# A decoder step on eight cores: every second product behind the memory keys, and all of the up projection, in two paired parts

## What was changed

Odd blocks of `out`, `cq`, `co` and `down`, and all of `up`, are now split: ScalarE and VectorE split the weight tiles, and also the activations (`cats`, `hgs`, `ops`, `gps`); TensorE runs a paired job for them. `gate` and the even blocks stay plain. PSUM then holds two halves, so the taker adds them. A split tile needs two slots' room, so the late tiles before the feed-forward part now have 3 pairs and 4 raw slots, and the feed-forward part 5 pairs and 8 raw slots. `hidden_T` moves to another buffer, the load order of the late tiles is changed, and the weights are split ahead by fewer jobs.

```diff
+def is_split(kind, i):
+    if kind in ("out", "cq", "co"):
+        return i % 2 == 1
+    return kind == "up" or kind == "down" and i[0] % 2 == 1 or kind not in LATE_KINDS
...
-EARLY_SLOTS, MEM_SLOTS, PLAIN_SLOTS = 4, 4, 8
-SLOTS = EARLY_SLOTS + MEM_SLOTS + PLAIN_SLOTS + 2 * MEM_SLOTS + 1
+EARLY_SLOTS, MEM_SLOTS = 4, 4
+LATE_PAIRS, LATE_RAWS, EXTRA_RAWS = (8, 9, 10), (11, 12), (13, 14)
+OVER_MEM = (15, 16, 17, 18)
+SLOTS = 20
...
-                  ([t for t in PLAIN if t not in FFN], _plain_slots[0:PLAIN_SLOTS]), (FFN, _plain_slots[PLAIN_SLOTS:] + _plain_slots[0:PLAIN_SLOTS]),
+                  ([t for t in LATE if t in SPLIT and t not in FFN], LATE_PAIRS), ([t for t in LATE if t not in SPLIT and t not in FFN], LATE_RAWS + EXTRA_RAWS),
+                  ([t for t in FFN if t in SPLIT], (4, 5) + LATE_PAIRS), ([t for t in FFN if t not in SPLIT], OVER_MEM + LATE_RAWS + EXTRA_RAWS),
...
+        def split_job(pe, n, x):
+            bank_start(pe, n)
+            b, k = bank_of(n), 0
+            last = sum(tile_words(t) for t in JOBS[n]["tiles"]) // P - 1
+            for t in JOBS[n]["tiles"]:
+                pe.wait_ge(w_split[LOW_BY[t][0]], LOW_BY[t][1])
+                for i in range(tile_words(t) // P):
+                    nc.tensor.matmul(PS[:, b, 0:2 * NO].rearrange("p (a t) -> p a t", a=2), view(t, 0, KB, P)[:, i], x[:, k],
+                                     start=(k == 0), stop=False, skip_group_check=True)
+                    mm = nc.tensor.matmul(PS[:, b, 0:NO], view(t, 1, KB, P)[:, i], x[:, k, 0], start=False, stop=(k == last), skip_group_check=True)
+                    k += 1
+            mm.then_inc(job_done, 1)
...
@@ residual_take
+            if is_split(JOBS[n]["kind"], (j, 0) if JOBS[n]["kind"] == "down" else j):
+                chains["dve"](nc.vector.tensor_tensor(hres[:, j, :], PS[:, bank_of(n), NO:2 * NO], before[:, j, :], ALU.add))
+                before = hres
             nc.vector.tensor_tensor(hres[:, j, :], PS[:, bank_of(n), 0:NO], before[:, j, :], ALU.add).then_inc(taken["dve"], 1)
...
@@ h_gain (ScalarE), and h_low (VectorE)
+            if kind != "down":
+                nc.scalar.activation(hgs[:, j, 0], hres[:, j, :], ACT.Copy, scale=PAR[:, gain + j:gain + j + 1]).then_inc(p_high, 1)
...
+            nc.vector.scalar_tensor_tensor(out=hgs[:, j, 1], in0=hres[:, j, :], scalar=PAR[:, gain + j:gain + j + 1],
+                                           in1=hgs[:, j, 0].bitcast(F32), op0=ALU.mult, op1=ALU.subtract).then_inc(p_low, 1)
...
@@ ffn_take (cq_take alike)
+            if part:
+                halves(dve, n, NO)
+                src = tmp[:, 0:NO]
...
@@ cross_take_sample (cross_take alike): one more copy on ScalarE ahead of the old one
+            nc.scalar.activation(ops[:, :, 0, OWN:].rearrange("p (g d) t -> p d g t", d=2), src, ACT.Copy).then_inc(p_high, 1)
             nc.scalar.activation(op[:, :, OWN:].rearrange("p (g d) t -> p d g t", d=2), src, ACT.Copy).then_inc(x_made, 1)
...
@@ hidden parts
+            nc.scalar.activation(gps[:, f, 0], gp[:, f, :], ACT.Copy).then_inc(p_high, 1)
...
+            nc.vector.tensor_tensor(gps[:, f, 1], gp[:, f, :], gps[:, f, 0].bitcast(F32), ALU.subtract).then_inc(p_low, 1)
...
@@ upto(): how far ahead of a late job the weights are split
-            return t + 6
+            if kind in ("out", "cq", "co") and i == KB - 1:
+                return t + 2
+            if kind == "down":
+                return t + 2 if is_split(kind, (i, 0)) else t + 5
+            return t + (3 if act else 2)
```

More of the change, by code:

```diff
@@ L108 @@
 FIRST_LATE = TILES.index(("memk", 0))
[L109 to L112, removed]
-EARLY_SLOTS, MEM_SLOTS, PLAIN_SLOTS = 4, 4, 8
-SLOTS = EARLY_SLOTS + MEM_SLOTS + PLAIN_SLOTS + 2 * MEM_SLOTS + 1
+LATE_KINDS = ("out", "cq", "co", "gate", "up", "down")
+def is_split(kind, i):
+    if kind in ("out", "cq", "co"):
+        return i % 2 == 1
+    return kind == "up" or kind == "down" and i[0] % 2 == 1 or kind not in LATE_KINDS
+SPLIT = [t for t, tile in enumerate(TILES) if is_split(*tile)]
+MEM = [t for t, (kind, _) in enumerate(TILES) if kind in ("memk", "memv")]
+LATE = [t for t, (kind, _) in enumerate(TILES) if kind in LATE_KINDS]
+FFN = [t for t in LATE if TILES[t][0] in ("gate", "up", "down")]
+EARLY_SLOTS, MEM_SLOTS = 4, 4
+LATE_PAIRS, LATE_RAWS, EXTRA_RAWS = (8, 9, 10), (11, 12), (13, 14)
+OVER_MEM = (15, 16, 17, 18)
+SLOTS = 20
 FIRST_JOBS = 6
@@ L141 @@
     LOW_BY[_t] = (_by, _low[_by])
-FFN = [t for t in PLAIN if TILES[t][0] in ("gate", "up", "down")]
-_plain_slots = list(range(EARLY_SLOTS + MEM_SLOTS, SLOTS - 1))
 FIRST_MK, FIRST_MV = TILES.index(("mk", 0)), TILES.index(("mv", 0))
@@ L162, in load_order @@
 def load_order():
[L164 to L167, removed]
+    late = [*(("memk", i) for i in range(5)), ("out", 0), ("out", 1), ("out", 2), ("memv", 0), ("memk", 5), ("out", 3), ("memk", 6), ("memk", 7),
+            ("out", 5), ("memv", 1), ("memv", 2), ("out", 4), ("memv", 3), ("out", 6), *(("memv", i) for i in range(4, 8))]
     late = [TILES.index(x) for x in late]
@@ L238, in slot @@
                 return sb(f"w_{name}{s}", "ring", [TILE], s * 2 * TILE + off, dt)
-            if s < EARLY_SLOTS + MEM_SLOTS:
+            if s < EARLY_SLOTS + MEM_SLOTS + len(LATE_PAIRS):
                 return sb(f"w_{name}{s}", "x", [TILE], (s - EARLY_SLOTS) * 2 * TILE + off, dt)
@@ L242, in slot @@
                 return sb(f"w_{name}{s}", "bias", [TILE], off, dt)
-            return sb(f"w_{name}{s}", "x", [TILE], (s - EARLY_SLOTS + MEM_SLOTS) % (2 * MEM_SLOTS + PLAIN_SLOTS) * TILE, dt)
-        SPLIT_SLOTS = [s for s in range(SLOTS) if s < EARLY_SLOTS + MEM_SLOTS or s == SLOTS - 1]
+            where, at = {11: ("x", 14 * TILE), 12: ("x", 15 * TILE), 13: ("v", 3 * TILE), 14: ("mk", 7 * KB * NO), 15: ("x", 4 * TILE),
+                         16: ("x", 5 * TILE), 17: ("x", 6 * TILE), 18: ("x", 7 * TILE)}[s]
+            return sb(f"w_{name}{s}", where, [TILE], at, dt)
+        SPLIT_SLOTS = [s for s in range(SLOTS) if s < EARLY_SLOTS + MEM_SLOTS + len(LATE_PAIRS) or s == SLOTS - 1]
         w_raw = [slot("raw", s, F32) for s in range(SLOTS)]
@@ L297, in weights_load @@
                 sp.wait_ge(so_turned, 1)
+            elif s in EXTRA_RAWS:
+                sp.wait_ge(job_done, JOBS_OF["memk"][6] + 1)
             elif t in FFN:
@@ L313, in split_high @@
                 else:
-                    nc.scalar.activation(w_hi[s][:, :], w_raw[s][:, :], ACT.Copy).then_inc(w_high, 1)
+                    n = tile_words(t)
+                    nc.scalar.activation(w_hi[s][:, 0:n], w_raw[s][:, 0:n], ACT.Copy).then_inc(w_high, 1)
                 count["high"] += 1
@@ L324, in low_part @@
                 return
-            op(w_lo[s][:, :], w_raw[s][:, :], w_hi[s][:, :].bitcast(F32), ALU.subtract).then_inc(w_split[LOW_BY[t][0]], 1)
+            n = tile_words(t)
+            op(w_lo[s][:, 0:n], w_raw[s][:, 0:n], w_hi[s][:, 0:n].bitcast(F32), ALU.subtract).then_inc(w_split[LOW_BY[t][0]], 1)
         def split_low(dve, upto):
@@ L338, in bank_of, with bank_start @@
             return BANK_OF[n]
-        def job_start(pe, n):
+        def bank_start(pe, n):
             before = BEFORE_IN_BANK[n]
@@ L345, in job_start @@
                 pe.wait_ge(taken[who], c)
+        def job_start(pe, n):
+            bank_start(pe, n)
             for t in JOBS[n]["tiles"]:
@@ L398, in narrow_job @@
             mm.then_inc(job_done, 1)
+        def split_job(pe, n, x):
+            bank_start(pe, n)
+            b, k = bank_of(n), 0
[8 more added lines that the diff above has]
+            mm.then_inc(job_done, 1)
         def plain_job(pe, n, x, ready=lambda k: None):
-            job_start(pe, n)
+            bank_start(pe, n)
             b, k = bank_of(n), 0
@@ L1392, in build @@
         nrb = sb("norm_rows_2", "rb", [5, NO])
-        gp = sb("hidden_T", "k", [FB, NO])
+        gp = sb("hidden_T", "logit", [FB, NO])
+        cats, ops, hgs, gps = (sb(n, w, [m, 2, NO], at, F32R) for n, w, m, at in (
+            ("cat_parts", "v", KB, 0), ("cross_parts", "v", KB, 0), ("gained_parts", "mk", KB, 5 * W8), ("hidden_parts", "k", FB, 0)))
+        PARTS_AT = {("cat", 0): 1, ("cat", 1): 2, **{("out", j): 3 + j for j in range(KB)}, **{("cross", i): KB + 3 + i for i in range(3)},
+                    **{("co", j): KB + 6 + j for j in range(KB)}, **{("hidden", f): 2 * KB + 6 + f for f in range(FB)}}
+        p_high, p_low = sem("parts_high"), sem("parts_low")
         silu_g, hid = sb("silu_gate", "pt", [2, NO]), sb("up_part", "pt", [2, NO], 2 * NO)
@@ L1429, in cat_scale, with cat_high, cat_low @@
                     .then_inc(cat_made, 1)
+        def cat_high(act, part):
+            act.wait_ge(cat_made, NP * (part + 1))
+            nc.scalar.activation(cats[:, NP * part:NP * (part + 1), 0], cat_src(part)[:, :, :], ACT.Copy).then_inc(p_high, 1)
+        def cat_low(dve, part):
+            r = slice(NP * part, NP * (part + 1))
```

(77 more changed lines are left out.)

## The computation

```python
# prompt and sample alike; h: (T, 1024), D_FF = 22 * 128
h1 = x + concat([rmsnorm(att, g_attn_out), rmsnorm(ml, g_mlstm_out)]) @ w_out      # "out"
q  = rmsnorm(h1, g_cross) @ w_cq                                                    # "cq"
o  = softmax(q @ mem_k.T / 16) @ mem_v          # mem_k, mem_v = rmsnorm(mem) @ w_ck, w_cv
h2 = h1 + o @ w_co                                                                  # "co"
hn = rmsnorm(h2, g_ffn)
h  = h2 + (silu(hn @ w_gate) * (hn @ w_up)) @ w_down                                # "gate", "up", "down"
y  = rmsnorm(h, g_final)
```

## The kernel as it stood

| | |
|---|---|
| time, median of 3 runs | 528.71 us (528.11 to 528.93) |
| profiled execution | 528.63 us, span 526.8 us |
| PE busy | 514.3 us (98%) |
| PEld busy (weight loads) | 494.6 us (94%) |
| DVE busy | 215.1 us (41%) |
| ACT busy | 184.2 us (35%) |
| POOL busy | 64.6 us (12%) |
| chain that ended last | PE 86%, issue 4%, DMA 4%, DVE 3%, ACT 2% |
| granted clock, cores | 0.992 to 0.995 |

### Profiler output for the unedited kernel

One profiled execution on the slowest core, in us unless ns is written; L12 is line 12 of the kernel. 1 busy time (PEld: TensorE's weight loads), 2 busy tenths in 40 slices (PEclk: granted clock), 3 DMA queues, 4 the chain that ended last, 5 costly groups with the idle time before them and its releaser, 6 DMA issues.

```text
span 526.8 us, 10005 instructions; the slowest of 8 cores (523.9 to 526.8 us)
## 1 busy us (share of the span) xinstructions
PE 514.3 (98%) x4266; PEld 494.6 (94%) x4266; DVE 215.1 (41%) x427; ACT 184.2 (35%) x314; POOL 64.6 (12%) x127
## 2 busy tenths in 40 slices
PE   9999999999999999999999999999999999999994
PEld 8899999999999999887999999998899999999994
DVE  2958945020558578632565662143011222221000
ACT  4995132121345344624563354243224000001002
POOL 0034060000330224100000001302030000000211
PEclk9999999999999999998999999999999999999998
DMA  8832285020646373943006996995299999997601
GB/s 210 284 114 64 73 137 127 1 80 5 191 120 145 104 262 97 351 179 121 1 1 204 310 298 179 311 343 153 62 287 339 337 319 321 284 261 217 222 1 42
DMA packets 29292, 94.27 MB, mean 179 GB/s; under 512 B 6200, under 2 KB 6488, under 8 KB 29248
## 3 DMA queue, kind: packets, MB, share of 16 engines
q1 hardware_dynamic: 22640, 76.00, 45.8%
q0 software_dynamic: 6608, 17.64, 12.7%
HBM read 87.73 MB, written 5.86 MB: 178 GB/s over the span
## 4 chain that ended last, share of the span: by engine, by line
PE 86%; issue 4%; DMA 4%; DVE 3%; ACT 2%; POOL 0%; SPq 0%; DVEq 0%; POOLq 0%; ACTq 0%
PE psum L410 30%; PE psum L431 20%; PE psum L356 14%; PE psum L1363 5%; DMA w_raw<-in_weights 4%; PE psum L394 2%; PE psum L424 2%; PE psum L1142 1%; PE psum L813 1%; PE psum L396 1%; PE psum L834 1%; PE psum L1123 1%; PE psum L830 1%; PE psum L1599 1%; PE psum L972 1%
## 5 line engine op out<-in xcount | busy, mean ns | idle before, releaser
L356 PE MATMUL psum<-x_parts,w_hi 128*128 128x384 f32 (+1 forms) x432 | 98.5, 323 | 1.9 <-DVE w_lo L325 0.8
L410 PE MATMUL psum<-gained,w_raw 128*128 128x136 f32 x832 | 97.2, 279 | 0.0
L410 PEld LDWEIGHTS psum<-gained,w_raw 128*128 128x128 f32 x832 | 96.8, 190 | 0.1
L431 PE MATMUL psum<-w_hi,x_parts 128*128 128x256 f32 x512 | 93.0, 284 | 0.4 <-ACT v_rows L628 0.4
L431 PEld LDWEIGHTS psum<-w_hi,x_parts 128*128 128x128 f32 x512 | 79.2, 191 | 1.6 <-issue 0.8
L356 PEld LDWEIGHTS psum<-x_parts,w_hi 128*128 128x128 f32 x432 | 73.2, 188 | 3.4 <-DVE w_lo L325 1.1
L431 PE MATMUL psum<-w_lo,x_parts 128*128 128x256 f32 x256 | 71.8, 281 | 0.0
L314 ACT ACTIVATE w_hi<-w_raw 128x1024 fp32r<-128x1024 f32 x44 | 45.7, 1053 | 64.5 <-DMA w_raw<-in_weights 64.3
L325 DVE TENSOR_TENSOR w_lo<-w_raw,w_hi 128x1024 fp32r<-128x1024 f32 x44 | 55.1, 1254 | 25.1 <-ACT w_hi L314 24.8
L356 PE MATMUL psum<-x_parts,w_lo 128*128 128x384 f32 (+1 forms) x192 | 61.4, 320 | 0.0
L431 PEld LDWEIGHTS psum<-w_lo,x_parts 128*128 128x128 f32 x256 | 48.9, 191 | 0.0
(11 more groups left out here) (344 smaller groups left out, 735.0 us busy)
## 6 DMA issues: line engine op xcount, KB each, us to landing
w_raw<-in_weights SPq DMA_DIRECT2D x129, 512.0 KB, 6.9
x_raw<-in_xT SPq DMA_DIRECT2D x8, 516.0 KB, 11.5
w_raw<-in_weights SPq DMA_DIRECT2D x8, 384.0 KB, 5.0
bias_far<-in_prompt_bias POOLq DMA_DIRECT2D x16, 191.8 KB, 7.7
out_kT_s<-k_T POOLq DMA_DIRECT2D x1, 2064.0 KB, 16.4
k_T<-in_win_kT POOLq DMA_DIRECT2D x1, 2048.0 KB, 11.5
v_rows<-in_win_v POOLq DMA_DIRECT2D x1, 2048.0 KB, 13.9
out_v_s<-v_rows POOLq DMA_DIRECT2D x1, 2048.0 KB, 9.6
```

The costliest lines, as they stand in the source:

```text
L356: mm = nc.tensor.matmul(PS[:, b, 0:c.stop - c.start], view(t, w, KB, P)[:, k], xhl[:, k, part, c], start=(k == 0 and w == 0 and part == 0) ...
L410: mm = nc.tensor.matmul(PS[:, b, 0:NO], w_raw[s][:, i * P:(i + 1) * P], x(k), start=(k == 0), stop=(k == last))
L431: mm = nc.tensor.matmul(PS[:, b, 0:2 * P], lhs(k, part, jb["part"]), view(t, w, 4, 2 * P)[:, i], start=(k == 0 and w == 0 and part == 0), ...
```

## Timing with the edit

Slower: a run takes 2.8% more time than it did.

| | before | after |
|---|---|---|
| time, median of 10 runs | 528.78 us | 543.5 us |
| ratio, 95% interval | | 1.0283 (1.0268 to 1.0298), 15.0 us more |
| profiled execution | 528.63 us, span 526.8 us | 542.19 us, span 540.4 us |
| DVE busy | 215.1 us | 294.6 us |
| ACT busy | 184.2 us | 238.5 us |

What follows compares the result with a forecast made beforehand. TensorE was taken to bound the changed stretch. Jobs +1.0 us, the copy before co 0.35, the end 0.4 and small gaps 0.3 were summed to +2.0 us: 530.7 us, within 527.0 to 536.0.

Steps and rivals of the forecast that it cites:

- fewer slots and a shorter lead may open small gaps, 0.3 us: TensorE's late jobs: fewer slots and splitting ahead by fewer jobs may leave small gaps between jobs, 0.3 us.
- VectorE is mostly idle, 58 us of added work over 190: VectorE: 46 more tiles to split at 1.25 us, 58 us, spread over some 190 us in which it is mostly idle.
- a split tile comes late from its three pair slots, 2 to 5 us: Late split tiles: three pair slots deliver one late, since ScalarE and VectorE work in order; some 2 to 5 us slower.
- the order on VectorE: ScalarE and VectorE work in order, named where a split tile comes late; no separate size given.
- The price of the jobs: TensorE's jobs: a plain block 0.231 us, a paired one 0.237 after its first; 34 of 38 changed jobs come out even.
- small term: Changed jobs on TensorE: four down jobs lose about 0.1 us each, or all 360 blocks 2 us; taken as +1.0 us.
- The quick first block: First block of a paired job: 0.19 us in the trace; if not repeated, 360 blocks lose 0.006 us each, 2 us.
- The rival, 15 us faster by a block of 0.19 us: All 360 paired blocks at 0.19 us save 15 us, less 1 us of waits: 515 us; chance of faster 0.18.
- The second copy ahead of co: Start of co: TensorE already waits 0.68 us for a ScalarE copy; a second copy adds an estimated 0.35 us.
- The second add at the end: End of the kernel: the last down block is split, so a second add of 0.30 us and a handoff add 0.4 us.

## Afterwards

### Why the prediction was wrong

Forecast were 530.7 us, within 527.0 to 536.0; it took 543.5, 15.0 us more than before (ratio 1.0283). The direction was right, the size was not.

- **The main cause.** The split tiles of out, cq and co and the work that they bring for ScalarE and VectorE come in the way of TensorE. With out, cq and co plain again and gate, up and down left as changed, the kernel takes 531.23 us: 12.1 of the 15.0 us are there. The slots and the load order alone, with every late product plain, cost 0.8 us. So the slots and the order make hardly any loss by themselves; it comes with the split that follows the landing, on two engines that work in order, for tiles that can be asked for only some jobs ahead. Splitting with all eight slots of before was not run, so how much of the loss needs the fewer slots is not shown; with one pair slot more the kernel took 539.68 us, 2.6 us less. No one wait is the whole: in the profiled execution the core that waited only 0.52 us for a split tile of out still took 8.5 us more than before.
- **The step that failed: "fewer slots and a shorter lead may open small gaps, 0.3 us".** No row stood behind the 0.3; beside it stood that VectorE is mostly idle, 58 us of added work over 190. The gaps came to 9.6 us on the slowest core (6.0, 1.8 and 1.8, below). VectorE's mean load was never the limit (55% over the span after). What counted was the moment. The last out tile is asked for when its slot comes free at 329.4 us, lands at 339.8, and is split at 343.0; TensorE wanted it at 338.6. ScalarE stood 7.4 us in front of the landing, and behind that split lay the activations that VectorE takes, in its order, ahead of its own part of the split. TensorE waits 4.35 us, and its next two jobs run 0.75 and 0.95 us long at a granted clock of 0.70 and 0.67 on the mean, 6 us in all. In the kernel before, the tiles asked for at that time took as long to land (10.7 to 10.9 us), and TensorE waited for none of them: it used a tile as it landed, and its eight slots held all eight tiles of out, so none had to be asked for behind an out job.
- **The way to slower that was named, "a split tile comes late from its three pair slots, 2 to 5 us", was the right mechanism at less than half its size, and given too little weight.** The range ended at 536. Taking the 2 MB of the cached memory out of the DMA's way takes 4.6 us back (538.28 us, ratio 1.0147 to 1.0246), and with it the waits for a landing in out and cq.
- **Said but not priced: the order on VectorE.** The prediction had it that the two engines work in order, and looked for no place where that bites. The new subtraction for the first half of the cross attention's output stands ahead of the scaling of the second half's probabilities; VectorE stands 6.8 us there, TensorE 1.8. Moved behind it, on top of a fourth pair slot, the stage takes 22.56 us and not 24.39. And the low part of a weight tile lies behind VectorE's wait of 4.2 us for the norm: 1.2 us of TensorE's time in cq and 1.2 at the second up job, even in the kernel in which no job of these stages waits for a landing. The Trainium skill, TensorE: Matmul & The Clock Gate, section Architectural detail: the array is 16× 32×32, not 1× 128×128, calls the queues of ScalarE and VectorE strictly first in, first out; the traces agree, work that was ready stood behind a wait of 4.2 to 6.8 us.
- **The price of the jobs was right, with its small term just past the upper end.** A paired block was put at 0.237 us against 0.231 for a plain one; it takes 0.236. The quick first block did not repeat behind a plain job (0.28 us). A plain and a paired job together take 3.75 us, before 3.70, and two down jobs 10.34, before 10.19: 34 x 0.05 + 4 x 0.15 = 2.3 us, where +1.0 was taken and 2 named as the bound. (The 544 columns that the prediction gives a plain block stand in no row; the rows show two passes of 136 a block. Its sum does not use them.)
- **The rival, 15 us faster by a block of 0.19 us, fell.** A block takes 0.236 us, and the first of a job 0.28. With the low pass widened from 136 to 272 columns a block takes 13 ns more, not 57 (136 columns at the granted 2.4 GHz), so the short pass was not being paid by its columns. The Trainium skill, same page, section LDWEIGHTS, gives P / 1.2 ns for a weight load of P columns; by it, as an estimate, a block with two loads of 128 takes no less than 213 ns in a row of such blocks. The measured 236 ns does not contradict that; no run here shows that the loads are what sets it.
- **The chains.** The second copy ahead of co was put at 0.35 us: TensorE's wait there goes from 0.68 to 1.28 us, 0.6. The second add at the end was put at 0.4 us; it starts 0.34 us after the first. Not in the sum was the longer take ahead of the memory values, where VectorE now adds the two halves first: TensorE's wait there goes from 0.39 to 0.94 us.

What the traces add up to, of 13.6 us between the two spans: late landing and the slow clock behind it 6.0; the subtraction's place 1.8; the low part behind other work in cq and up 0.38 + 1.44 = 1.8; pace 2.3; before co, before the memory values and at the end 1.5; 0.2 are not assigned. The sizes shift when one of them is mended, as two runs showed: issuing the 2 MB load of the cached memory later, behind out's tiles, gave back 2.5 us of 6 (541.3 us), since a tile of cq then came late (a wait of 3.25 us); a fourth pair slot gave back 2.6, since ScalarE then stood 5 us before the landing of a cq tile with the first cq job's activations behind it. All three mended (no 2 MB load, fourth slot, later subtraction) gave 535.4 us. Not tried was splitting without making ScalarE wait ahead of its other work, so how much of the last 7 us the order of the engines holds is not settled beyond the two waits of 1.2 us.

### What to carry to other kernels

When a tile that was used as it landed gets a conversion on the way, price the path and not the load of the engines: time to ask, landing in that very stretch, each engine's part, and what stands in front of them in order, against the moment of use. An engine may be busy for 44% of the span, as ScalarE was, and still stand for 7 us in front of something, and whatever is placed behind that comes late. And look up the price of the new form of matmul in a trace that already holds it: here its rows said before the change that nothing was to be gained.

### What was not expected of the hardware

- After the wait of 4.35 us four blocks of TensorE still took 0.24 us each; then they took 0.44, at a granted clock of 0.50 from 344.6 to 347.1 us; that cost 1.7 us on top. In the same execution the clock fell on one more core, behind a wait of 4.72 us, and on none of the six others, whose waits in out were 0.52 to 3.23 us. In the kernel with all three mended, whose longest wait there is 1.3 us, the clock stayed at 1.00 from out to up.
- The length of the wait alone does not tell whether the clock falls. With the fourth slot and the later subtraction it fell on three of eight cores, around waits of 1.45, 1.46 and 1.72 us; on the slowest it was 0.55 on the mean from 351.5 to 355.3 us, and a plain job took 3.8 us there. With the fourth slot alone it fell on one core, around a wait of 1.72 us, while four others had the same wait of 1.72 us and kept 1.00. With the low pass at full width it fell behind waits of 1.93 and 2.30 us and not behind 2.23 and 2.48. What differs is not known.
- 136 columns in the f32r low pass cost nearly as much as 272: a block takes 0.236 us for 272 + 136, 0.25 us for 272 + 272, while a plain f32 block of two 136-column records takes 0.231.
- A 512 KB tile that lands in 6.0 us on the median took 10.4 us where another queue had 2 MB under way. With that load moved behind or left out, the tiles asked for at the same time (328 to 332 us, slowest core) landed in 4.2 to 5.3 us.
